# The first norm's weight: multiplied into the weight tiles by POOL, in place of the normed rows

## What was changed

The rows are scaled by the inverse root alone. The norm's weight is turned into a column tile, `mix_gain` [128, 8], and POOL multiplies each unit of `w_in` and `w_gate` by it in place in `raw`, ahead of the split of that unit (`gain_unit`). The spreading matmuls and their two copies by ACT are gone, the mean of the squares moves from ACT to DVE, and the order of some early steps changes.

```diff
+        mix_gain = sb("mix_gain", [P, KT])
-        mix_gain = probs[:, 2:4, :].rearrange("p a n -> p (a n)")
...
+        def gained(n):
+
+            return units[n][0] in ("in", "gate")
...
+            def gain_unit(n):
+
+                if n >= len(units) or not gained(n):
+                    return
+                w = P_CHUNKS[units[n][1]][2] if units[n][0] == "in" else 512
+                slot, kt = n % RAW_SLOTS, units[n][-1] * UNIT_KT
+                pool.wait_ge(raw_in[slot], 16 * (n // RAW_SLOTS + 1))
+                nc.gpsimd.tensor_tensor(raw[:, slot, :, 0:w], raw[:, slot, :, 0:w],
+                                        mix_gain[:, kt:kt + UNIT_KT].unsqueeze(2).broadcast_to([P, UNIT_KT, w]),
+                                        ALU.mult).then_inc(raw_gained, 1)
+
-            def split(n):
+            def split(n, between=None):
...
-                pool.wait_ge(raw_in[slot], 16 * (n // RAW_SLOTS + 1))
+                if gained(n):
+                    pool.wait_ge(raw_gained, units_gained(n))
+                else:
+                    pool.wait_ge(raw_in[slot], 16 * (n // RAW_SLOTS + 1))
...
-                for t in range(TT):
-                    if l == 0 and t == TT - 1:
-                        split(0)
-                    pool.wait_ge(ms_done, t + 1)
-                    pow_step(row_rs[:, 0, t:t + 1], row_ms[:, 0, t:t + 1], 1).then_inc(rs_done, 1)
-                if l == 0:
+                    for t in range(TT):
+                        row_step(t)
+                else:
+                    for t in range(TT - 1):
+                        row_step(t)
+                    pool.wait_ge(gain_ready, 1)
+                    gain_unit(0)
+                    split(0, lambda: row_step(TT - 1))
+                    gain_unit(1)
                     split(1)
+                gain_unit(2)
...
                     split(n)
+                    gain_unit(n + 1)
...
                 over_blocks(pool, over_rows)
+                if l < DEPTH - 1:
+                    pool.wait_ge(cleared, l + 1)
+                    pool.sem_inc(entered, 1)
+                    pool.wait_ge(gain_ready, 1)
+                    gain_unit(0)
+                    gain_unit(1)
...
-                spread_gain(ones[0:1, :].bitcast(F32) if l else o_rows[0:1, 1, 1, :])
                 if l == 0:
                     pe.wait_ge(pre_i, 16)
+                pe.wait_ge(mix_in, 16)
+                nc.tensor.transpose(G[1][:, 0:KT], prow[0:KT, :], ident[0:KT, 0:KT]).then_inc(gain_turned, 1)
                 norm_turn(0)
...
-                act.wait_ge(ss_act, t + 1)
-                nc.scalar.activation(row_ms[:, 0, t:t + 1], row_ss[:, 0, t:t + 1], ACT.Copy, scale=1.0 / D_MODEL,
-                                     bias=EPS).then_inc(ms_done, 1)
...
-                    if t == (0 if l else 1):
-                        for a in range(2):
-                            act.wait_ge(gain_spread, a + 1)
-                            nc.scalar.activation(mix_gain[:, a * 512:(a + 1) * 512], G[a][:, :],
-                                                 ACT.Copy).then_inc(gain_ready, 1)
...
-                    nc.vector.scalar_tensor_tensor(xn[:, t, cols], X[:, t, cols], row_rs[:, 0, t:t + 1],
-                                                   mix_gain[:, cols], ALU.mult, ALU.mult).then_inc(xn_done, 1)
+                    nc.vector.tensor_scalar(xn[:, t, cols], X[:, t, cols], row_rs[:, 0, t:t + 1], None,
+                                            ALU.mult).then_inc(xn_done, 1)
...
+                norm_mean(0)
                 norm_scale(0)
+                norm_mean(1)
                 norm_scale(1)
+                norm_mean(2)
+                norm_scale(2)
                 norm_lo(0)
-                norm_scale(2)
+                norm_mean(3)
+                norm_scale(3)
                 norm_lo(1)
-                norm_scale(3)
                 norm_lo(2)
                 norm_lo(3)
```

More of the change, by code:

```diff
@@ L462, in hybrid_block @@
         par_turned = sem("par_turned")
-        gain_spread = sem("gain_spread")
+        mix_in = sem("mix_in")
+        gain_turned = sem("gain_turned")
+        raw_gained = sem("raw_gained")
         gain_ready = sem("gain_ready")
@@ L556, in hybrid_block @@
         w_known = sem("w_known")
-        early_sems = [par, row_par, gain_in, x_gained, gain_spread, gain_ready, hi_by_left, *raw_in, split_hi, split_done, unit_used, par_turned, pcol_ready,
+        early_sems = [par, row_par, gain_in, x_gained, mix_in, gain_turned, raw_gained, gain_ready, hi_by_left, *raw_in, split_hi, split_done, unit_used, par_turned, pcol_ready,
                       lam_summed, lam_exped, gains_ready, ss_act, ss_dve, ms_done, rs_done, xn_done, nt_done,
@@ L597, in layer_of, with units_gained @@
             return w[l:l + 1]
+        def gained(n):
+            return units[n][0] in ("in", "gate")
+        def units_gained(n):
+            return sum(gained(m) for m in range(n + 1))
         def unit_source(unit, l):
@@ L640, in first_units, with gain_rows @@
                     sp.dma_start(raw[:, unit, :, 0:w], unit_source(units[unit], l)).then_inc(raw_in[unit], 16)
+            def gain_rows(l):
+                sp.dma_start(prow[ROW_MIX:ROW_MIX + 8, :],
+                             layer_of(norm_mix_g, l).rearrange("a (r c) -> (a r) c", c=P)).then_inc(mix_in, 16)
             def parameters(l):
-                sp.dma_start(prow[ROW_MIX:ROW_MIX + 8, :],
-                             layer_of(norm_mix_g, l).rearrange("a (r c) -> (a r) c", c=P)).then_inc(par, 16)
+                if l:
+                    gain_rows(l)
                 sp.dma_start(prow[ROW_FFN:ROW_FFN + 8, :],
@@ L666, in parameters @@
                              layer_of(w_router_expert, l).rearrange("a (k p) n -> p (a k) n", p=P)).then_inc(row_par, 16)
-            def gain_rows(l):
-                sp.dma_start(mix_gain[0:1, :], layer_of(norm_mix_g, l)).then_inc(gain_in, 16)
             def bias_rows(l, gh, dst, done):
@@ L811, in _ @@
                 over_blocks(sp, over_weights)
-                if l < DEPTH - 1:
-                    sp.wait_ge(et_turned, 2 * N_EXPERTS)
-                    gain_rows(l + 1)
                 sp.wait_ge(summed_up, l + 1)
@@ L839, in split @@
                                             ALU.mult, ALU.add).then_inc(split_hi, 1)
+                    if between:
+                        between()
                     pool.wait_ge(split_hi, n + 1 if n < UNITS_K else n)
@@ L849, in _, with row_step @@
             for l in range(DEPTH):
-                if l:
-                    pool.wait_ge(cleared, l)
-                    pool.sem_inc(entered, 1)
+                def row_step(t):
+                    pool.wait_ge(ms_done, t + 1)
+                    pow_step(row_rs[:, 0, t:t + 1], row_ms[:, 0, t:t + 1], 1).then_inc(rs_done, 1)
                 if l:
@@ L874, in _ @@
                     if n == len(units) - 1:
-                        pool.wait_ge(gain_in, 32)
+                        pool.wait_ge(gain_in, 16)
                         gain_step(0, 0)
@@ L1002, in bias_table @@
                                      aqT[0:N_BUCKETS, a, 0:SPAN // 2], start=True, stop=True).then_inc(pre_mm, 1)
-            def spread_gain(one):
-                pe.wait_ge(gain_in, 16)
-                for a in range(2):
-                    nc.tensor.matmul(G[a][:, :], one, mix_gain[0:1, a * 512:(a + 1) * 512], start=True,
-                                     stop=True).then_inc(gain_spread, 1)
             def norm_turn(t):
-                pe.wait_ge(xn_done, 2 * (t + 1))
                 if t >= 2:
@@ L1014, in norm_turn @@
                 for a in range(2):
+                    pe.wait_ge(xn_done, 2 * t + a + 1)
                     bank = banks[4 + 2 * (t % 2) + a]
@@ L1340, in _ @@
                 fills[0] = 0
-                spread_gain(ones[0:1, :].bitcast(F32) if l else o_rows[0:1, 1, 1, :])
                 if l == 0:
                     pe.wait_ge(pre_i, 16)
+                pe.wait_ge(mix_in, 16)
+                nc.tensor.transpose(G[1][:, 0:KT], prow[0:KT, :], ident[0:KT, 0:KT]).then_inc(gain_turned, 1)
                 norm_turn(0)
                 norm_turn(1)
-                pe.wait_ge(par, 16 * 6)
+                pe.wait_ge(par, 16 * 5)
                 nc.tensor.transpose(G[TT - 1][:, 0:N_ROWS], prow[:, :],
@@ L1739, in _ @@
                 n = UNITS_K
-                act.wait_ge(raw_in[n % RAW_SLOTS], 16 * (n // RAW_SLOTS + 1))
+                act.wait_ge(raw_gained, n + 1)
                 act.wait_ge(unit_used, n - 1)
@@ L1833, in link, with norm_mean @@
                 v.wait_ge(dve[l], links[0])
+            def norm_mean(t):
+                v.wait_ge(ss_act, t + 1)
+                nc.vector.tensor_scalar(row_ms[:, 0, t:t + 1], row_ss[:, 0, t:t + 1], 1.0 / D_MODEL, EPS, ALU.mult,
+                                        ALU.add).then_inc(ms_done, 1)
             def norm_scale(t):
@@ L2389, in _ @@
```

(11 more changed lines are left out.)

## The computation

```python
def rms_norm(x, g):
    xf = x.astype(jnp.float32)
    y = xf * lax.rsqrt(jnp.mean(xf * xf, axis=-1, keepdims=True) + EPS)
    return (y * g.astype(jnp.float32)).astype(x.dtype)

def hybrid_mixer(h, ...):
    proj = h @ w_in                              # w_in [1024, 3108]: q, k, v of three attentions
    ...                                          # the three attentions -> branches
    y = jnp.einsum('bsnw,nwd->bsnd', branches, w_branch)
    gates = jax.nn.sigmoid(h @ w_gate + b_gate)  # w_gate [1024, 3 * 1024]
    return jnp.sum(gates.reshape(bsz, seq, 3, 1024) * y, axis=2) @ w_out

def reference(x, ...):                           # x [1, 512, 1024], DEPTH = 2
    for l in range(DEPTH):
        h = rms_norm(x, norm_mix_g[l])           # the weight that the change moves
        x = x + hybrid_mixer(h, ...)
        h = rms_norm(x, norm_ffn_g[l])
        x = x + hier_moe(h, ...)
    return x
```

## Baseline

| | |
|---|---|
| time, median of 3 runs | 1384.19 us (1383.55 to 1385.33) |
| profiled execution: span, mean granted TensorE clock | 1383.4 us, 0.991 |
| PE busy | 1350.4 us, 98% of the span |
| DVE busy | 912.4 us, 66% |
| ACT busy | 594.1 us, 43% |
| POOL busy | 786.5 us, 57% |
| of POOL: `w_hi` (line 838), x142 | 149.6 us, 1053 ns each |
| of POOL: `w_lo` (line 844), x288 | 359.4 us, 1269 ns each |
| POOL idle ahead of line 838 until TensorE freed a buffer | 407.6 us |
| chain of work that ended last | PE 91%, DVE 4%, POOL 1%, ACT 1% |

### One profiled run, no edit

How to read it: one execution, slowest core, us unless ns; L and a number is a source line. 1 busy time by engine, 2 the same in 40 slices (tenths; PEclk the granted TensorE clock), 3 DMA queues, 4 the chain that set the end, 5 groups by cost and what they waited for, 6 DMA issues and landing times.

```text
span 1383.4 us, 19992 instructions
## 1 busy us (share of the span) xinstructions
PE 1350.4 (98%) x7000; PEld 1054.2 (76%) x7000; DVE 912.4 (66%) x2009; ACT 594.1 (43%) x1244; POOL 786.5 (57%) x599
## 2 busy tenths in 40 slices
PE   7999999999999999999889999999999999999997
PEld 5788877777777877778577888777777778777784
DVE  4487866646684357999445787665566742589983
ACT  4323334333433145777443322334334421377771
POOL 4566654454445664768655576445444457557783
PEclk9999999999999999999989999999999999999999
DMA  5436422223221579999642242222232127699994
GB/s 155 131 92 175 129 70 88 59 82 102 81 74 62 199 276 341 360 372 362 130 133 77 61 123 90 76 82 73 69 104 89 59 81 262 240 381 367 364 335 108
DMA packets 115066, 225.35 MB, mean 163 GB/s; under 512 B 18666, under 2 KB 28324, under 8 KB 114958
## 3 DMA queue, kind: packets, MB, share of 16 engines
q1 hardware_dynamic: 102526, 198.64, 42.4%
q0 software_dynamic: 9936, 16.81, 5.3%
q10 hardware_dynamic: 2496, 8.52, 1.6%
HBM read 216.52 MB, written 31.25 MB: 179 GB/s over the span
## 4 chain that ended last, share of the span: by engine, by line
PE 91%; DVE 4%; issue 1%; POOL 1%; ACT 1%; DMA 1%; POOLq 0%; SPq 0%; DVEq 0%; ACTq 0%
PE bank L993 24%; PE bank L995 22%; PE bank L994 22%; PE bank L1169 4%; PE bank L1290 3%; PE bank L1181 3%; PE bank L1202 2%; PE bank L1250 2%; PE bank L1122 1%; PE bank L1192 1%; POOL w_lo L844 1%; PE bank L1135 1%; DVE probs L2022 1%; PE bank L1260 1%; PE bank L1018 1%
## 5 line engine op out<-in xcount | busy, mean ns | idle before, releaser
L838 POOL TENSOR_SCALAR w_hi<-raw 128x1024 fp32r<-128x1024 f32 (+2 forms) x142 | 149.6, 1053 | 410.8 <-PE bank L995 407.6
L844 POOL TENSOR_TENSOR w_lo<-raw,w_hi 128x512 fp32r<-128x512 f32 (+2 forms) x288 | 359.4, 1269 | 16.4 <-ACT w_hi L1743 4.6
L994 PE MATMUL bank<-w_hi,hT_lo 128*128 128x512 f32 (+2 forms) x696 | 259.1, 372 | 0.0
L993 PE MATMUL bank<-w_lo,hT_hi 128*128 128x512 f32 (+2 forms) x576 | 217.0, 377 | 1.9 <-DVE hT_lo L1847 1.1
L995 PE MATMUL bank<-w_hi,hT_hi 128*128 128x512 f32 (+2 forms) x576 | 212.2, 368 | 0.0
L993 PE MATMUL bank<-hT_lo,w_hi 128*128 128x512 f32 x384 | 159.5, 415 | 0.0
L995 PE MATMUL bank<-hT_hi,w_hi 128*128 128x512 f32 x384 | 150.7, 392 | 0.0
L994 PE MATMUL bank<-hT_hi,w_lo 128*128 128x512 f32 x384 | 150.3, 391 | 0.0
L994 PEld LDWEIGHTS bank<-w_hi,hT_lo 128*128 128x128 f32 x696 | 131.7, 189 | 20.3
L993 PEld LDWEIGHTS bank<-w_lo,hT_hi 128*128 128x128 f32 x576 | 108.9, 189 | 27.7 <-issue 8.6
L995 PEld LDWEIGHTS bank<-w_hi,hT_hi 128*128 128x128 f32 x576 | 108.9, 189 | 17.8
(11 more groups left out here) (361 smaller groups left out, 2898.0 us busy)
## 6 DMA issues: line engine op xcount, KB each, us to landing
raw<-in_w_gate SPq DMA_DIRECT2D x48, 512.0 KB, 3.8
work<-in_w_ff_gate SPq DMA_DIRECT2D x46, 512.0 KB
work<-in_w_ff_up SPq DMA_DIRECT2D x46, 512.0 KB
work<-in_w_ff_down SPq DMA_DIRECT2D x23, 1024.0 KB
raw<-in_w_in SPq DMA_DIRECT2D x40, 512.0 KB, 3.6
raw<-in_w_branch SPq DMA_DIRECT2D x24, 512.0 KB, 3.7
w_lo_raw<-in_w_ff_down SPq DMA_DIRECT2D x10, 1024.0 KB
X<-in_w_ff_gate SPq DMA_DIRECT2D x20, 512.0 KB
```

Source lines behind the costliest of these rows:

```text
L838: nc.gpsimd.tensor_scalar(w_hi[:, two, :, 0:w], raw[:, slot, :, 0:w], 1.0, 0.0, ALU.mult, ALU.add).then_inc(split_hi, 1)
L844: last = nc.gpsimd.tensor_tensor(w_lo[:, two, kk, 0:w], raw[:, slot, kk, 0:w], w_hi[:, two, kk, 0:w].bitcast(F32), ALU.subtract)
L993: nc.tensor.matmul(out_ap, s_hi, m_lo, start=start, stop=False)
L994: nc.tensor.matmul(out_ap, s_lo, m_hi, start=False, stop=False)
```

## Timing with the edit

The edit cost 3.0% of the run time.

The kernel after took 1426.33 us (median of 4 runs, 1423.83 to 1428.85), the kernel before 1384.51 us beside it: ratio 1.0304, 95% interval 1.0292 to 1.0316. It is slower by about 42 us.

What follows compares the result with a forecast made beforehand. TensorE was taken to bound the kernel, busy 98% of the span, with POOL loaded where TensorE waits for it. About 15 us lost less 4 at the starts, 11 net and a little more, gave 1396 us, range 1386 to 1409.

Steps and rivals of the forecast that it cites:

- gate units cost nothing: In the gates: units stand 6.5 to 8 us apart, so POOL's added multiply there should cost nothing.
- POOL's unit becomes longer than TensorE's in the projection: Projection's plain stretches: POOL's unit lasts 6.1 to 6.7 us against TensorE's 5.44, losing about 6 us a layer.
- The price of the multiply: Each projection and gate unit: one more two-input POOL instruction over 128x1024, put at 2.4 to 3.0 us.
- POOL's idle 1.75 us a unit: Projection's plain stretches before the change: POOL works about 3.7 us of TensorE's 5.44 us unit and idles 1.75.
- POOL's short units: First chunk's four short projection units, 2.9 us of TensorE each: 1 to 2 us more lost if they press POOL.
- a little for POOL's instructions lengthened by DVE: Unsized allowance on top of the net 11 us, for DVE lengthening POOL's instructions.
- the starts give back 4 us: Layer starts: without the spread, 3 us gained in the first layer and 1 us in the second.
- The strongest way to the other side: Projection: multiply near 1.5 us fits POOL's idle 1.75, leaving the starts' gain, 1380 us; faster by over 0.2% had 0.13.

## Review

### Why the prediction was wrong

It forecast slower, 1396 us with a range of 1386 to 1409; the kernel took 1426.33 us. The way was right, the size was not: 42 us and not 12.

The main cause is the multiply on POOL, and it costs twice, by two different ways. In the projection it makes POOL's time for a unit of weights longer than TensorE's (5.62 us against 5.44 us in plain stretches) and takes the idle time that had absorbed POOL's and DVE's holds of each other, so TensorE waits for POOL. In the attention it makes DVE's instructions between two SBUF tiles stand still while it runs, and TensorE waits for DVE. With nothing multiplied, so that the weight is left out, the kernel took 1386.14 us; with only the projection's units multiplied 1409.58 us, with only the gates' 1406.47 us, with both 1426.33 us. So the projection's multiplies cost 23.4 us alone and 19.9 us on top of the gates', the gates' 20.3 us alone and 16.7 us on top of the projection's.

- **That gate units cost nothing** was the step that failed. It argued that gate units stand 6.5 to 8 us apart (in the timeline before it is 6.0 to 10.2 us), so that POOL has time for one more instruction. POOL had the time: in the attention none of TensorE's waits was for it. But while the multiply runs, DVE's instructions from SBUF to SBUF stand still, 2.07 us where the same shape took 0.48 us before, and TensorE waits for the probabilities that they scale (7.6 us for line 2051 of the kernel after, 2.6 us for line 2047). The attention lost 18.6 us in both layers. About 3 us of that came by TensorE's clock: behind the longest stall of each layer it was granted 0.50 (1.2 GHz) for 3.4 us, where it stayed at 1.00 in the kernel before, and that cost 1.5 us each time. Three runs show that it is the hold and not POOL's load: without gate multiplies the attention lost 0.6 us in both layers; with the multiply cut into eight pieces, and POOL's time for a unit up from 1.9 to 3.2 us, it lost 4.9 us in the profiled execution, which was the shortest (7.4 us more than without, by medians); and in a form that took 3.1 us of POOL but hardly held DVE, 6.1 us.
- **That POOL's unit becomes longer than TensorE's in the projection** was right, and in the runs the loss follows POOL's unit: 0.8 us a layer without the multiply, 8.3 and 13.1 us at 5.62 us a unit, 29.7 and 31.5 us at 6.85 us. The price of the multiply was put too high (2.4 to 3.0 us; 1.9 us in a plain stretch, 2.0 us on average in the projection). The loss was still mis-sized, 7 to 8 us a layer where 8.3 and 13.1 us were measured. What was missing is that POOL's idle 1.75 us a unit had been absorbing DVE's holds: beside DVE's multiplies of the heads only 0.92 us of it was left in the kernel before. The allowance of "a little for POOL's instructions lengthened by DVE" was 1.5 us in one stretch, where DVE's four head multiplies took 7.12 us in place of 3.35 us. In the second layer another 1.5 us came by a granted clock of 0.50 at 780.7 us, and 3.2 us were lost by the fifth unit, where POOL's short units with the multiply took 3.6 us against TensorE's 3.2 us (the prediction had 2.9 us) and TensorE also waited 4.2 us for the split of the rows; how the two share those 3.2 us is not shown.
- **That the starts give back 4 us** was wrong. With the spread of the weight gone and nothing multiplied, the kernel was no faster than before (ratio 1.0014). The rows are scaled 2.5 us sooner, at 6.60 us, but the projection's first matmul starts at 15.68 us and not at 14.65 us, since POOL takes the root of the last row tile (13.37 us) between the two halves of unit 0's split, and that tile's mean stands behind other work on DVE. TensorE's clock was also granted at 0.50 until 21.7 us there. Putting POOL's and DVE's order back, with the multiplies kept, moved the first matmul by 0.15 us only and the time not beyond the noise (1427.24 us): the root of the third tile then came at 12.16 us (11.63 us before the change), behind its mean on DVE, and unit 0's multiply of 1.16 us lay behind that. Whether the old order would gain without the multiplies was not tried.

The strongest way to the other side, a multiply of about 1.5 us that fits into POOL's idle 1.75 us and leaves the gain at the starts, did not come: the multiply took 1.9 us, and the starts gained nothing. That one of 1.5 us would still have held DVE in the attention is argued from these rows and not shown.

### What to carry to other kernels

An engine's idle time beside another engine is not free room: ask first which instructions on the other engine need the same way to SBUF, and whether those stand on the path that sets the end. Here one POOL instruction of 1.9 us with two tensor inputs made DVE's 0.48 us into 2.07 us, in stretches where POOL itself had time to spare. Where POOL must do such work beside a DVE chain that matters, short instructions hold it less, even if they take longer in all; and slack that a profile shows may already be absorbing something, as POOL's 1.75 us were.

### What was not expected of the hardware

- The hold goes both ways and adds up when neither engine idles: with the multiply added, DVE's four head multiplies went from 3.35 to 7.12 us, and POOL's three steps beside them grew by 1.5 us.
- It depends on the form of POOL's instruction and not only on its length. When the multiply was a TENSOR_SCALAR with a column as its scalar, it ran 1.56 us for 128x512, and a DVE instruction of 0.48 us with two SBUF inputs ran inside it at full speed; 12 of 14 such did, and the other two took 0.4 us longer. The Trainium skill ("SBUF — State Buffer", section "Who interferes with whom") has a DVE instruction with two SBUF inputs contend with a POOL instruction that reads SBUF; for this form the measurement differs, and it decides.
- That form is slow: 1.56 us for 128x512, where POOL's copy, a TENSOR_SCALAR with constants, took 1.05 us for 128x1024 and its multiply of two tensors 1.90 us for 128x1024. The Trainium skill ("GPSIMD Engine Reference", section "Engine selection") puts one-input work near line rate and two-input work at about twice DVE's time. For 128x512, POOL's `w_lo` took 1.29 us and its multiply 1.04 us, where DVE's two-input head multiply took 0.68 us: `w_lo` fits that, the multiply is somewhat faster. The copy's 1.05 us for 128x1024 fits the first; the form with the column, at three times the copy's time for the same size, does not.
